# Two gate tiles in the decode softmax, the delta rule's norm in the memory stage, and a memory softmax by banks

### What is the reference?

```python
h = rmsnorm(x, lp['norm1_g'])
z = h @ lp['w_in']
(a_raw, cq_raw, ckv_raw, kr_raw, qkv_raw, z_gate, b_raw, alpha_raw, mq_raw, gate_raw) = split(z)
a_out = u * gmlp_spatial(v, lp['gm_ws'], lp['gm_b'])                        # A
b_out = mla_attention(qn, qr, kn, kr_all, ckv_all, lp['mla_w_uv'], ...)     # B, paged cache when decoding
o, s_new = gdn_chunked(gq, gk, gv, beta, gdec, gdn_s0)                      # C, the delta rule
c_out = rmsnorm(o, lp['gdn_out_g']) * silu(z_gate)
k = rmsnorm(mem_k, lp['mem_kn_g'])                                          # M, 256 memory tokens, 4 heads
p = softmax(einsum('nthe,nshe->nhts', q, k) * MEM_DIM ** -0.5)
m_out = einsum('nhts,nshe->nthe', p, v)
branches = stack([a_out, b_out, c_out, m_out])
proj = einsum('ntbw,bwd->ntbd', branches, lp['w_branch'])
x = x + einsum('ntbd,ntbd->ntd', sigmoid(gate_raw), proj) @ lp['w_out']
x = x + hier_moe(rmsnorm(x, lp['norm2_g']), lp)
```

### Which lines change?

- The gates' tiles 8 and 9 move from the 16 of the delta rule to the decode attention (2 there, and still 16 and now 6 in the next two stages). TensorE multiplies them behind the transposes of the keys' roots, ahead of the wait for the exponential. The matmul for the decoded tokens' own latent rows and its copy go to the start of that stage, and one of the two copies of the roots goes from DVE to ACT.
- The delta rule's stage ends at the root of its norm. The reciprocal, the last product and the decode state's update go to the memory stage, ahead of the copies of the keys and values.
- The first two gate tiles of the memory stage are loaded into the two buffers of the branch weights, during the delta rule's stage.
- The memory softmax runs by banks: the maximum, its product with the scale, the exponential (which takes the maximum as its bias, out of the bank), the sum, the reciprocal and the product.
- In prompt attention ACT copies gate tile 2 ahead of the root of the keys' sums, not behind it.
- In the projection, `mixed` lies in a part of `sq`.

```diff
-MLA_TILES, GDN_TILES = 8, 16
+MLA_TILES, DECODE_TILES, GDN_TILES = 8, 2, 16
+GDN_AT = MLA_TILES + DECODE_TILES
...
@@ memory: sync @@
-            q0 = MLA_TILES + GDN_TILES
+            q0 = GDN_AT + GDN_TILES
...
-                gate_load(sp, S, A, l, F, r % 2, q0 + r, used=r - 1)
+                gate_load(sp, S, A, l, F, r % 2, q0 + r, used=r - 1 if r >= 4 else None)
...
+            sp.wait_ge(S("state_s_ready"), 1)
+            sp.dma_start(A["o_gdns"][l], F["st"][:]).then_inc(S("kv_stored"), 16)
@@ memory: tensor @@
             for r in range(2):
-                gate_multiply(pe, S, E, F, r, 0, 6 + r)
+                gate_multiply(pe, S, E, F, 2 + r, 0, 6 + r)
...
-            for r in range(2, 6):
+            for r in range(2, 4):
                 gate_multiply(pe, S, E, F, r % 2, r // 2, 6 + r % 2, r - 1)
...
-            for r in range(6, 8):
-                gate_multiply(pe, S, E, F, r % 2, 3, 4 if r == 6 else 6)
-            pe.wait_ge(S("p_ready"), 1)
-            pe.wait_ge(S("sc_copied"), 4)
+            for r in range(4, 6):
+                gate_multiply(pe, S, E, F, r % 2, 2, 4 if r == 4 else 6)
             for c in range(2):
+                pe.wait_ge(S("p_ready"), 2 * c + 2)
@@ memory: scalar @@
-            act.wait_ge(S("sc_copied"), 4)
-            nc.scalar.activation(sc[:], sc[:], ACT.Exp, scale=MEM_SCALE).then_inc(S("exp_done"), 1)
-            gates(6, 7)
+            for i in range(4):
+                c, a = i // 2, i % 2
+                act.wait_ge(S("mx_ready"), i + 1)
+                for b in range(2):
+                    h = 2 * b + a
+                    nc.scalar.activation(sc[:, c, h, :], bank[i][:, MEM * b:MEM * b + MEM], ACT.Exp,
+                                         bias=mx[:, c, h:h + 1], scale=MEM_SCALE).then_inc(S("exp_done"), 1)
+            gates(4, 5)
@@ memory: vector, behind the decoded queries @@
+            step(nc.vector.reciprocal(F["osq"][:], F["osq"][:]))
+            step(nc.vector.tensor_tensor(brT[:, 4:6, :], F["oT"][:], F["osq"][:], ALU.mult), wait=False)
+            wide = [P, 16, HD]
+            step(nc.vector.tensor_tensor(F["pr"][:], F["v16"][:, 2, :].unsqueeze(2).to_broadcast(wide),
+                                         F["rs"][:, HD:2 * HD].unsqueeze(1).to_broadcast(wide), ALU.mult))
+            flat = F["st"][:].rearrange("p a b -> p (a b)")
+            step(nc.vector.scalar_tensor_tensor(flat, flat, F["rs"][:, GS - 1:GS],
+                                                F["pr"][:].rearrange("p a b -> p (a b)"), ALU.mult, ALU.add),
+                 "state_s_ready", wait=False)
             for c in range(2):
                 dve.wait_ge(S("kv_done"), c + 1)
@@ memory: vector, the softmax @@
-                step(nc.vector.tensor_reduce(mxa, two, AX.X, ALU.max))
-                step(nc.vector.tensor_tensor(sc[:, c].rearrange("p (b a) s -> p a b s", a=2)[:, a], two,
-                                             mxa.unsqueeze(2).to_broadcast([P, 2, MEM]), ALU.subtract),
-                     "sc_copied")
-            dve.wait_ge(S("exp_done"), 1)
-            step(nc.vector.tensor_reduce(sm[:], sc[:], AX.X, ALU.add))
-            step(nc.vector.reciprocal(sm[:], sm[:]))
...
+                step(nc.vector.tensor_reduce(of(mx, c, a), bank[i][:].rearrange("p (h s) -> p h s", h=2), AX.X,
+                                             ALU.max))
+                step(nc.vector.tensor_scalar(of(mx, c, a), of(mx, c, a), -MEM_SCALE, None, ALU.mult), "mx_ready",
+                     wait=False)
+            for i in range(4):
+                c, a = i // 2, i % 2
+                two = sc[:, c].rearrange("p (b a) s -> p a b s", a=2)[:, a]
+                dve.wait_ge(S("exp_done"), 2 * i + 2)
+                step(nc.vector.tensor_reduce(of(sm, c, a), two, AX.X, ALU.add))
+                step(nc.vector.reciprocal(of(sm, c, a), of(sm, c, a)))
+                step(nc.vector.tensor_tensor(two, two, of(sm, c, a).unsqueeze(2).to_broadcast([P, 2, MEM]), ALU.mult),
+                     "p_ready", wait=False)
@@ mla_prompt: scalar @@
+            gate(2, 0)
             act.wait_ge(S("kss_ready"), 1)
             nc.scalar.activation(krss[:], krss[:], ACT.Sqrt, bias=eps, scale=1.0 / HD).then_inc(S("kroot_ready"), 1)
-            gate(2, 0)
             gate(3, 4)
@@ mla_decode: sync, tensor, scalar, vector @@
             for i in range(2):
-                sp.wait_ge(S(f"gw{i}_loaded"), 16)
+                gate_load(sp, S, A, l, F, i, GDN_AT + i, used=i + 1)
+            for i in range(2):
+                sp.wait_ge(S(f"gw{i}_loaded"), 32)
...
+            pe.matmul(bank[3][0:32, P:P + RANK], C("sel832")[0:N, :], ckvn[0:N, 2, :], start=True, stop=True)
             pe.wait_ge(S("sox_ready"), 1)
...
-            pe.matmul(bank[6][0:32, 0:RANK], C("sel832")[0:N, :], ckvn[0:N, 2, :], start=True, stop=True)\
-                .then_inc(S("rep_done"), 1)
+            for r in range(DECODE_TILES):
+                gate_multiply(pe, S, E, G, r, 1, 7 - r)
             pe.wait_ge(S("exp_done"), 2)
+            pe.wait_ge(S("gate_copied"), 1)
...
+            act.wait_ge(S("rT_done"), 1)
+            nc.scalar.copy(rT[32:64, :], bank[5][0:32, :]).then_inc(S("rT_copied"), 1)
+            gate_copy(nc, act, S, E, G, 0, 7)
             act.wait_ge(S("shift"), 1)
...
+            gate_copy(nc, act, S, E, G, 1, 6)
@@ gdn: sync, vector @@
+            for i in range(2):
+                gate_load(sp, S, A, l, F, 2 + i, GDN_AT + GDN_TILES + i)
-            for r in range(12, GDN_TILES + 2):
-                gate_load(sp, S, A, l, F, r % 2, MLA_TILES + r, used=r - 1)
-            sp.wait_ge(S("state_s_ready"), 1)
-            sp.dma_start(A["o_gdns"][l], st[:]).then_inc(S("stored"), 16)
+            for r in range(12, GDN_TILES):
+                gate_load(sp, S, A, l, F, r % 2, GDN_AT + r, used=r - 1)
...
-            step(tt(pr[:], v16[:, 2, :].unsqueeze(2).to_broadcast(wide), kvec.unsqueeze(1).to_broadcast(wide),
-                    ALU.mult))
-            step(stt(st[:].rearrange("p a b -> p (a b)"), st[:].rearrange("p a b -> p (a b)"), eg,
-                     pr[:].rearrange("p a b -> p (a b)"), ALU.mult, ALU.add), "state_s_ready", wait=False)
-            dve.wait_ge(S("oroot_ready"), 2)
-            step(v.reciprocal(osq[:], osq[:]))
-            step(tt(brT[:, 4:6, :], oT[:], osq[:], ALU.mult))
```

More of the change, by code:

```diff
@@ L349, in project @@
         bias = ph.sb("bias", [P, 2, P])
-        mixed = ph.sb("mixed", [P, 2, T])
+        mixed = sq[:, 0:2, :]
         few = gsq[:].rearrange("p c e -> p (c e)")[:, 0:TM_W]
@@ L467, in _ @@
             dve.wait_ge(S("u_ready"), 1)
-            step(tt(brT[:, 0:2, :], mixed[:], uT[:], ALU.mult))
+            step(tt(brT[:, 0:2, :], mixed, uT[:], ALU.mult))
             with dve.Fori(MIX_AT + 1, FM_N // 2) as t:
@@ L653, in _ @@
             sp.wait_ge(S("kv_ready"), 1)
+            sp.wait_ge(S("state_s_ready"), 1)
+            sp.dma_start(A["o_gdns"][l], F["st"][:]).then_inc(S("kv_stored"), 16)
             for i in range(2):
                 sp.dma_start(A["o_mem"][l, :, i], kv[:, :, 256 * i:256 * i + 256]).then_inc(S("kv_stored"), 16)
+            sp.wait_ge(S("gate_done"), 2)
             for i in range(2):
@@ L659, in _ @@
             sp.wait_ge(S("wbr_loaded"), 32)
-            sp.wait_ge(S("kv_stored"), 32)
+            sp.wait_ge(S("kv_stored"), 48)
         @ph.b.tensor
@@ L691, in _ @@
             pe.wait_ge(S("kv_ready"), 1)
-            pe.wait_ge(S("gate_copied"), 6)
+            pe.wait_ge(S("gate_copied"), 4)
             for c in range(2):
@@ L726, in _ @@
             pe.wait_ge(S("cv_loaded"), 16)
-            pe.wait_ge(S("gate_copied"), 7)
+            pe.wait_ge(S("gate_copied"), 5)
             for i in range(16):
@@ L733, in _ @@
             pe.wait_ge(S("pT_copied"), 4)
-            pe.wait_ge(S("gate_copied"), 8)
+            pe.wait_ge(S("gate_copied"), 6)
             for h in range(H):
@@ L753, in gates @@
                 for r in tiles:
-                    gate_copy(nc, act, S, E, F, r, 4 if r == 6 else 6 if r == 7 else 6 + r % 2)
+                    gate_copy(nc, act, S, E, F, r, 4 if r == 4 else 6 if r == 5 else 6 + r % 2)
             gates(0, 1)
@@ L763, in _ @@
                                      scale=1.0 / HD).then_inc(S("qroot_ready"), 1)
-            gates(2, 3, 4, 5)
+            gates(2, 3)
             act.wait_ge(S("kss_ready"), 1)
@@ L826, in _, with of @@
             step(nc.vector.tensor_scalar(scs[:], scs[:], sms[:], None, ALU.mult), "ps_ready", wait=False)
+            def of(x, c, a):
+                return x[:, c].rearrange("p (b a) -> p a b", a=2)[:, a]
             for i in range(4):
@@ L830, in _ @@
                 dve.wait_ge(S("sc_done"), 4 * c + 3 + a)
-                two = bank[i][:].rearrange("p (h s) -> p h s", h=2)
-                mxa = mx[:, c].rearrange("p (b a) -> p a b", a=2)[:, a]
-                step(nc.vector.tensor_reduce(mxa, two, AX.X, ALU.max))
```

(50 more changed lines are left out.)

### What did one profiled run look like?

How to read it: one execution, slowest core, us unless ns; L and a number is a source line. 1 busy time by engine, 2 the same in 40 slices (tenths; PEclk the granted TensorE clock), 3 DMA queues, 4 the chain that set the end, 5 groups by cost and what they waited for, 6 DMA issues and landing times. The chain is left out here.

```text
span 1499.2 us, 21954 instructions
## 1 busy us (share of the span) xinstructions
PE 1282.0 (86%) x8090; PEld 898.4 (60%) x8090; DVE 775.3 (52%) x1738; ACT 325.7 (22%) x646; POOL 185.0 (12%) x180
## 2 busy tenths in 40 slices
PE   7988878989889699878789888789797897898787
PEld 4956567967577534534359665679675775444243
DVE  5764647673562534342456646576735625344343
ACT  1122513210121221301111224131102212212120
POOL 5374300000000000000063743000000000000000
PEclk9998989999899799999989989899998997999997
DMA  6533322136159399999855423320361783999996
GB/s 232 192 120 94 124 61 85 43 100 252 42 195 398 113 337 357 392 402 372 329 207 179 132 84 121 73 80 36 107 246 46 248 341 135 371 394 399 411 373 249
DMA packets 95890, 317.58 MB, mean 212 GB/s; under 512 B 18977, under 2 KB 22833, under 8 KB 94257
## 3 DMA queue, kind: packets, MB, share of 16 engines
q1 hardware_dynamic: 88368, 297.40, 53.7%
q0 software_dynamic: 7424, 18.89, 4.0%
HBM read 412.92 MB, written 3.98 MB: 278 GB/s over the span
## 5 line engine op out<-in xcount | busy, mean ns | idle before, releaser
L326 POOL DMA_INDIRECT ckTa_l<-in_ckvT,ids x32 | 36.9, 1155 | 602.8 <-DVE ids L412 590.0
L601 PE MATMUL bank<-hT,reused 128*128 128x264 f32 x384 | 97.1, 414 | 15.0 <-PEq L284 12.4
L601 PE MATMUL bank<-hT,reused_l 128*128 128x264 f32 x384 | 95.4, 409 | 13.6 <-PEq L284 12.2
L601 PEld LDWEIGHTS bank<-hT,reused 128*128 128x128 f32 x384 | 78.0, 206 | 32.5 <-issue 13.8
L601 PEld LDWEIGHTS bank<-hT,reused_l 128*128 128x128 f32 x384 | 76.8, 203 | 30.5 <-issue 13.6
L2510 DVE TENSOR_TENSOR xT<-xT,bank 128x264 f32<-128x264 f32 x112 | 46.8, 428 | 71.6 <-PE bank L2267 69.8
L311 DVE TENSOR_TENSOR moe_low_l<-bank,moe_high_l 128x512 fp32r<-128x512 f32 x24 | 15.4, 685 | 48.9 <-ACT moe_high_l L2353 48.9
L2211 PE MATMUL bank<-moe_G,xTM 128*128 128x256 f32 x240 | 38.7, 317 | 1.8 <-ACT hT L2329 1.3
L2211 PEld LDWEIGHTS bank<-moe_G,xTM 128*128 128x128 f32 x240 | 34.8, 218 | 8.8 <-issue 5.0
L311 DVE TENSOR_TENSOR moe_low<-bank,moe_high 128x512 fp32r<-128x512 f32 x24 | 15.4, 685 | 47.2 <-ACT moe_high L2353 47.2
L2266 PE MATMUL bank<-moe_Q,moe_high 128*128 128x264 f32 x96 | 30.5, 340 | 10.7 <-DVE xT L2510 5.4
(11 more groups left out here) (1031 smaller groups left out, 2930.6 us busy)
## 6 DMA issues: line engine op xcount, KB each, us to landing
hold<-in_w_x SPq DMA_DIRECT2D x132, 512.0 KB
hold_l<-in_w_x SPq DMA_DIRECT2D x132, 512.0 KB
early<-in_w_x SPq DMA_DIRECT2D x96, 512.0 KB, 9.4
early_l<-in_w_x SPq DMA_DIRECT2D x96, 512.0 KB, 9.8
reused<-in_w_gate SPq DMA_DIRECT2D x32, 512.0 KB, 3.6
reused_l<-in_w_gate SPq DMA_DIRECT2D x32, 512.0 KB, 3.6
reused<-in_w_x SPq DMA_DIRECT2D x28, 512.0 KB, 13.0
branch_cst<-in_w_x SPq DMA_DIRECT2D x28, 512.0 KB, 11.6
```

The source lines that it names most:

```text
L326: return pool.indirect_dma_start(into, None, rows, index)
L601: mm = pe.matmul(E["bank"][to][:, 0:T], F["wf"][slot][:, k, :], E["hT"][:, k, :], start=k == 0, stop=k == KT - 1)
```

### How long did it take before?

| what | value |
|---|---|
| time, three runs | 1509.89, 1493.26, 1506.46 us, median 1506.46 us |
| profiled execution | 1501.02 us, span 1499.2 us |
| mean granted clock of TensorE | 0.929 |
| busy PE (TensorE) | 1282.0 us (86%) |
| busy DVE (VectorE) | 775.3 us (52%) |
| busy ACT (ScalarE) | 325.7 us (22%) |

### Faster or slower?

The edit saved 3.5% of the run time.

The changed kernel takes 1449.31 us (median of four, 1446.73 to 1457.02), against 1506.31 us for the kernel before: a ratio of 0.9653, 95% interval 0.961 to 0.9697. The ratio compares mean times: by it the change is worth some 52 us, while the two medians differ by 57.0. Its profiled execution has a span of 1448.1 us and a granted clock of 0.944 (before: 1499.2 us and 0.929).

The account below looks back on a forecast made before the run. TensorE's chain, with its waits, was taken to set each stage's length between barriers. Terms of 8.2 + 3 + 5 + 3.8 = 20 us in layer 0, a little less in layer 1, gave about 38 us: 1468 us, between 1456 and 1483.

Parts of the forecast that it names:

- Two tiles out of the memory stage and their 0.80 us wait: Memory stage: two gate tiles fewer ahead of its keys save 7.39 us, plus the 0.80 us wait for their load.
- Decode attention: Decode attention: two gate tiles of 7.39 us fit TensorE's 7.14 us idle hole; counted as nothing, at worst 1 us.
- Prompt attention: Prompt attention: copying gate tile 2 first lets the next tile begin earlier, then the keys' norm limits; about 3 us.
- The delta rule's end: Between delta rule and memory stage: moving reciprocal, product, state's store and last gate load cuts 7.09 us to some 2; 5 won.
- the moved norm: Memory stage: moved VectorE work, 3.45 us of it reciprocal, fits before the keys' copy, where VectorE idles 10.34 us; comes out even.
- The memory softmax: Memory softmax: the 3.82 us ahead of the transposes go, as the first two banks are divided while two tiles run.
- The way to the other side: Whole kernel: denser matmuls draw a granted clock of 0.87, not 0.929; at most some 85 us longer, ending near 1550 us.

### Why was the prediction wrong?

The forecast was 1468 us (1456 to 1483), 38 us faster; measured were 1449.31 us, some 52 us faster by the ratio of the means and 57.0 by the medians. The direction and the places were right, the size was not.

**The main cause of the time won** is that TensorE no longer waits in four places per layer: two gate tiles went from the memory stage into a 7.14 us hole of the decode softmax and two loads went ahead of a stage's end (with these two parts alone the kernel took 1469.68 us against 1497.36, ratio 0.9804), a copy in prompt attention was put ahead of a root (alone 1492.19 against 1507.88, ratio 0.9898), and the memory softmax was cut into banks (alone 1493.68 against 1507.88, ratio 0.9918). The three gains add up to 3.8%, the whole change has 3.47%; their intervals cover the difference. The waits that went come to 20.1 us in layer 0 and 19.6 in layer 1, and TensorE's idle time fell by 39.4 us in all (1499.2 - 1282.0 before, 1448.1 - 1270.3 after). So the forecast of 38 us was near for the waits. That the whole idle time came out so near is in part luck: 4.7 us of new waiting at the start of the delta rule were made up by idle time that went elsewhere.

**The step that failed** was to price each wait by its idle time alone and to keep the lengths that the matmuls behind it had in the trace of before; a change of these lengths was put at nothing. They were lengths partly at 1.2 GHz. Before, the work right behind the four waits ran at a granted clock of 0.66 to 0.82 and took 34.8 us in layer 0 and 33.4 in layer 1; in the changed kernel the same work ran at 1.00 and took 25.4 and 25.6 us. That is some 17 us; other matmuls got slower, and TensorE's busy time fell by 11.7 us net, from 1282.0 to 1270.3. These 11.7 us are most of what the sum lacked: the span fell by 51.1 us, 13 more than forecast. That it is the waits that cost the clock was shown by filling them: with 80 matmuls put into these waits whose results nothing uses, and nothing else changed, the kernel took 1490.44 us against 1507.88 (ratio 0.9893, 0.9828 to 0.9959) and its mean granted clock rose from 0.929 to 0.949. The traces of all eight kernels, with both layers and the four places, say the same of 64 stretches (at the higher clock 3.73 us for the gate tile in the prompt, 7.18 for the latent products, 7.36 for the first two memory tiles, 1.91 to 2.13 for the transposes of the probabilities): behind a wait of more than 3 us 27 of 30 took longer than that, behind 2.28 to 2.89 us 2 of 8, and behind 1.51 us or less 1 of 26. The Trainium skill describes this: "TensorE: Matmul & The Clock Gate", in the section "HAM oscillation — how this bites in real kernels", tells of bursts of matmuls that each start at the lower clock because of a wait ahead of them. The traces here agree in the main, with 0.66 to 0.82 behind waits and 1.00 without them; that page has it at every wait of its kernel, and here 3 of 30 stretches kept the higher clock.

Term by term, for layer 0:

- Two tiles out of the memory stage and their 0.80 us wait, forecast 8.2 us: right as a wait and as work. The keys' matmuls started 11.1 us earlier in the stage (18.66 us after its first matmul, not 29.73), and the 2.9 us beyond 8.2 are the first two tiles, 7.36 us instead of 10.24.
- Decode attention, forecast "nothing, at worst 1 us" lost: 2.8 us won. Two tiles (7.29 us) fill the hole as computed, and behind it the transposes and the latent products take 7.9 us instead of 10.0.
- Prompt attention, forecast 3 us: 5.9 us won in layer 0 and 4.2 in layer 1. With the copy alone 2.7 us of it were the wait; 1.7 and 1.3 us were two gate tiles that ran faster, the second behind a wait of 1.88 us that stayed as it was, so its 1.3 us are not explained.
- The delta rule's end, forecast 5 us: the wait fell by 5.6 us, right as a size. The forecast put it down to VectorE's norm, the state's store and the last gate load together. With the norm put back at the stage's end the wait was 2.28 us, only 0.77 more, and the kernel's time could not be told from that of the whole change. With the gate loads alone made early the wait fell from 7.09 to 2.28 us: the last gate load, with the state's store queued behind it, held the barrier.
- That the moved norm, 3.44 us of reciprocal among it, comes out even in the memory stage was right: the copy of the keys follows at 361.24 us, ahead of the end of the second half of the keys' matmuls.
- The memory softmax, forecast 3.8 us: the wait went, and another 2.5 us came from the transposes and value products (5.6 us, not 8.1).
- Not in the forecast: the delta rule's stage lost 5.4 us at its start, 4.3 in layer 0 (24.5 us, not 20.2, from its first matmul to the sums of the squares) and 1.1 in layer 1 (20.8, not 19.7), where a gate load came later (in layer 0 4.88 us of waiting instead of 1.81, and the two tiles behind it 9.08 us instead of 7.39; in layer 1 2.90 us of waiting instead of 1.29).

The way to the other side that the forecast named, denser matmuls drawing a lower granted clock, had the sign wrong: 0.944 after, 0.929 before. The forecast read the mean clock of 0.929 as a property of the load; it was in part the mark of the waits.

What stays open: the late gate load at the start of the delta rule. In layer 0 that wait was 1.81 us in the kernel before, and 2.27 and 3.21 us in two kernels that do the same up to there (with the early loads alone, and with the memory softmax alone), so it varies by itself. In the three kernels with the two tiles in the decode attention it was 4.34 to 5.26 us, in the five without them 1.81 to 4.52. That points to a part of the change in it, and was not tried. In the changed kernel the load left 5.98 us after the stage's first load (6.45 before), but TensorE could go on 8.4 us later (5.3 before), so it was not issued later. Nor was it settled why the stages of projection, mixing and experts are 3.9 us shorter, or why the two tiles ahead of the memory's transposes take 8.3 and 8.4 us and not 7.39.

### What carries over to other kernels?

A wait of TensorE costs its length and then some of the matmuls behind it; compare the granted clock of the stretch behind each wait with that of a stretch without one, and price those matmuls at the higher clock when the wait is to go. Take that as the most that can be won: here 17 us by the stretches behind the waits, and 11.7 us in TensorE's whole busy time. Work that TensorE has to do anyway is best put into such holes; even matmuls that nothing uses made this kernel faster by about 1% (0.4% to 1.7%). Such a hole is left in the changed kernel: TensorE waits 3.52 us at the start of the delta rule, and the two tiles behind it take 9.46 us in layer 0, where two tiles elsewhere take 7.36; filling it was not tried. Where a stage ends at a barrier, look at the last loads and stores in the queue before the arithmetic: here a load for the next stage, issued late only because its buffer came free late, and the store behind it cost 4.81 us of waiting (7.09 to 2.28), and all of the norm 0.77.

### What did the runs show that was not expected?

- Matmuls that nothing uses shortened the kernel by some 16 us (1490.44 against 1507.88, ratio 0.9893).
- The clock's answer to a wait is not the same each time. Behind the same wait of 3.69 us a gate tile took 5.41 us in one kernel and 3.73 in another. Behind a filled wait the latent products took 7.18 us in layer 0 and 8.85 in layer 1. A wait of 2.28 us was followed by 7.36 us in one layer and 9.04 in the other.
- TensorE waited 1.81, 2.27 and 3.21 us for the same 512 KB gate load at the start of the delta rule (layer 0), in three kernels that do the same up to there.
